# Accumulating matmuls in two row tiles of 64 partitions instead of one of 128

## What was changed

A unit that is not final, not walked by token half for a waiting reader (`by_half`) and has no transposes in its middle (`quarter`) takes a new order. Each 128-row step of the contraction becomes two matmuls on 64 rows each. At one time the lower 64 partitions work on one token half and the upper 64 on the other, so they write different banks; in a second turn over both pieces the roles are exchanged. A semaphore `half_rows` orders the second turn behind the first, and a wait on `piece_used` orders the first turn behind the unit before it.

```diff
-                if not final:
+                if not final and not by_half and quarter is None:
+                    pieces = []
+                    for turn in range(2):
+                        for n in range(2):
+                            if turn == 0:
+                                pieces.append(open_piece(n, 512))
+                            h, l = pieces[n]
+                            if turn == 0 and not first:
+                                pe.wait_ge(piece_used, S.at(2 * (S.u - 1) + n + 1, "u", 2))
+                            if turn == 1:
+                                pe.wait_ge(half_rows, S.at(S.g - 1 + n, "g"))
+                            cs = slice(n * 512, n * 512 + 512)
+                            for i in range(k_n):
+                                for x_, w_ in ((a_hi, h), (a_hi, l), (a_lo, h)):
+                                    for half in range(2):
+                                        a = half ^ turn
+                                        rows = slice(64 * half, 64 * half + 64)
+                                        last = mm(acc[:, a, cs], x_[rows, at + i, P * a:P * a + P], w_[rows, i, :],
+                                                  start=first and turn == 0 and i == 0 and x_ is a_hi and w_ is h, stop=False)
+                            if turn == 0:
+                                last.then_inc(half_rows, 1)
+                                S.g += 1
+                            else:
+                                close(last)
+                elif not final:
                     for n in range(2):
                         h, l = open_piece(n, 512)
```

More of the change, by code:

```diff
@@ L446, in build_program @@
         released = sem("released")
+        half_rows = sem("half_rows")
         WARM = hid_both[:, 0, 0, 0:P].bitcast(F32)
@@ L974, in step @@
                     mul_b(4, first, False)
-                mlp_walk(pe, S, FFN1_CHUNKS, {"u": 4, "p": 4, "c": 2}, lambda: first_unit("F"), step,
+                mlp_walk(pe, S, FFN1_CHUNKS, {"u": 4, "p": 4, "c": 2, "g": 4}, lambda: first_unit("F"), step,
                          lambda: mul_b(4, False, True))
@@ L981, in step @@
                     mul_b(2, first, False)
-                mlp_walk(pe, S, FFN2_CHUNKS, {"u": 4, "p": 4, "c": 2}, lambda: first_unit("F"), step,
+                mlp_walk(pe, S, FFN2_CHUNKS, {"u": 4, "p": 4, "c": 2, "g": 4}, lambda: first_unit("F"), step,
                          lambda: mul_b(2, False, True))
```

## The computation

```python
def squared_relu_mlp(xn, w1, w2):
    h = jax.nn.relu(xn @ w1)
    return (h * h) @ w2                     # 4096 -> 1024: w2 is touched

# retention_mixer
    return (jax.nn.silu(g) * y) @ w_out     # 2048 -> 1024: w_out is touched in part

# hybrid_layer
    x = x + merged @ w_o                    # 1024 -> 1024: half of w_o is touched
    gate, up = jnp.split(h2 @ w_gu, [D_FF_2], axis=-1)
    return x + (jax.nn.silu(gate) * up) @ w_down   # 2816 -> 1024: w_down is touched
```

## Baseline

| what | value |
|---|---|
| median of 3 runs | 2346.31 us |
| the profiled execution, its own time | 2348.27 us |
| its span | 2346.5 us |
| TensorE busy (matmuls) | 2317.8 us, 99% |
| VectorE busy | 1571.9 us, 67% |
| ScalarE busy | 1215.9 us, 52% |
| DMA of 434 MB | 185 GB/s on average |

### Its profile

One profiled execution on the slowest core, in us unless ns is written; L12 is line 12 of the kernel. 1 busy time (PEld: TensorE's weight loads), 2 busy tenths in 40 slices (PEclk: granted clock), 3 DMA queues, 4 the chain that ended last, 5 costly groups with the idle time before them and its releaser, 6 DMA issues.

```text
span 2346.5 us, 31261 instructions
## 1 busy us (share of the span) xinstructions
PE 2317.8 (99%) x12466; PEld 1943.3 (83%) x12466; DVE 1571.9 (67%) x1654; ACT 1215.9 (52%) x1359; POOL 85.4 (4%) x134
## 2 busy tenths in 40 slices
PE   9999999899999999999999999999999999999998
PEld 7788888788888788887788887888888887888887
DVE  7666666776567765686576567867656667677565
ACT  6545435464456744464454356544644656446444
POOL 0000030200000000000000001000000000000000
PEclk9999999999999999999999999999999999999999
DMA  7454655734444355545454444445454544444543
GB/s 273 181 178 173 252 198 189 217 123 188 189 177 156 136 200 214 198 171 188 179 202 180 188 188 175 163 163 210 171 199 176 217 180 171 163 182 180 203 171 142
DMA packets 72137, 434.23 MB, mean 185 GB/s; under 512 B 11680, under 2 KB 12000, under 8 KB 26464
## 3 DMA queue, kind: packets, MB, share of 16 engines
q1 hardware_dynamic: 59760, 400.83, 44.8%
q0 software_dynamic: 12272, 31.91, 4.6%
HBM read 430.73 MB, written 6.16 MB: 186 GB/s over the span
## 4 chain that ended last, share of the span: by engine, by line
PE 93%; DVE 3%; ACT 1%; DMA 1%; issue 1%; SPq 0%; POOL 0%; DVEq 0%; ACTq 0%; POOLq 0%
PE pair L818 22%; PE pair L821 11%; PE acc L789 10%; PE acc L790 10%; PE acc L791 10%; PE pair L789 6%; PE pair L791 5%; PE pair L790 5%; PE pair L830 4%; PE pair L831 2%; DVE w_lo L1977 1%; PE pair L1049 1%; PE pair L964 1%; PE pair L866 1%; PE acc L1225 1%
## 5 line engine op out<-in xcount | busy, mean ns | idle before, releaser
L1977 DVE TENSOR_TENSOR w_lo<-raw,w_hi 128x2048 fp32r<-128x2048 f32 (+1 forms) x402 | 866.2, 2176 | 111.3 <-ACT w_hi L1349 107.6
L1349 ACT ACTIVATE w_hi<-raw 128x2048 fp32r<-128x2048 f32 (+1 forms) x402 | 717.5, 1806 | 52.5 <-PE acc L791 44.3
L818 PE MATMUL pair<-act,w_hi 128*128 128x512 f32 x1920 | 602.7, 395 | 0.0
L821 PEld LDWEIGHTS pair<-act,w_lo 128*128 128x128 f32 x1920 | 360.7, 188 | 84.8
L821 PE MATMUL pair<-act,w_lo 128*128 128x256 f32 x1920 | 377.2, 278 | 0.0
L789 PE MATMUL acc<-w_hi,hid 128*128 128x512 f32 x848 | 334.0, 394 | 0.0
L790 PE MATMUL acc<-w_lo,hid 128*128 128x512 f32 x848 | 330.4, 390 | 0.0
L791 PE MATMUL acc<-w_hi,hid 128*128 128x512 f32 x848 | 330.3, 389 | 0.0
L1507 ACT ACTIVATE gate<-pair 128x512 f32<-128x512 f32 x104 | 62.2, 598 | 457.6 <-PE pair L821 435.4
L818 PEld LDWEIGHTS pair<-act,w_hi 128*128 128x128 f32 x1920 | 295.5, 189 | 3.6
L2184 DVE TENSOR_TENSOR gate<-pair,gate 128x512 f32<-128x512 f32 x104 | 71.8, 690 | 255.3 <-ACT gate L1507 254.9
(11 more groups left out here) (293 smaller groups left out, 2692.1 us busy)
## 6 DMA issues: line engine op xcount, KB each, us to landing
raw<-weights SPq DMA_DIRECT2D x354, 1024.0 KB, 6.7
raw<-weights SPq DMA_DIRECT2D x52, 512.0 KB, 4.0
work<-bias_scratch POOLq DMA_DIRECT2D x32, 192.0 KB, 2.8
val<-gains POOLq DMA_DIRECT2D x11, 512.0 KB, 4.0
bias_scratch<-bias_rows POOLq DMA_DIRECT2D x4, 1024.0 KB, 19.2
hid<-u_rows POOLq DMA_DIRECT2D x20, 142.0 KB, 8.3
work<-ret_gn_w POOLq DMA_DIRECT2D x8, 256.0 KB, 5.3
work<-ret_gn_b POOLq DMA_DIRECT2D x8, 256.0 KB, 6.3
```

What stands on the lines that cost most here:

```text
L818: mm(tiles(o[:, 512 * n:512 * n + 512]), h[:, k, n * P:(n + 1) * P], both[:, :, k, :], start=k == 0, stop=False)
L821: last = mm(o[:, 512 * n:512 * n + SEQ], l[:, k, n * P:(n + 1) * P], both[:, 0, k, :], start=False, stop=k == KT - 1)
L1349: run(w_hi[slot][:, part], raw[slot][:, part], ACT.Copy).then_inc(hi_done, 1)
L1977: tt(w_lo[slot][:, part], raw[slot][:, part], w_hi[slot][:, part].bitcast(F32), ALU.subtract).then_inc(lo_done, 1)
```

## Timing with the edit

New time over old: 1.0107, so slower.

| | before | change |
|---|---|---|
| median | 2346.22 us (4 runs, 2345.94 to 2347.33) | 2371.14 us (4 runs, 2369.76 to 2374.36) |
| ratio | | 1.0107, 95% interval 1.0094 to 1.012 |
| profiled execution, own time | 2348.27 us | 2370.84 us |
| its span | 2346.5 us | 2369.0 us |
| matmuls | 12466 | 14578 (2112 more) |

A second series gave 2370.12 us beside 2346.39, ratio 1.0102 (1.0085 to 1.0119). The two series put the loss at 23.7 and 24.9 us. The forecast was 21.1.

What follows compares the result with a forecast made beforehand. TensorE, busy 99% of the span, was taken to bound the kernel. Pair steps 0, edges 21.1 and waits 0 sum to 21.1 us on the median 2346.31: 2367.4 us, 0.9% slower, range 2343 to 2385.

Steps and rivals of the forecast that it cites:

- The bound: Whole kernel: TensorE is busy 99% of the span, so its time gained or lost is the kernel's, one for one.
- How much is touched: Second-matrix units: 54 units with 2112 matmuls, 479.9 us of TensorE, become 2112 pairs on 64 rows.
- The step from pair to pair: Inside the 54 units: a pair steps at the 128-row form's 0.227 us, term 0; bounds 24 us less, 30 us more.
- the 0.014 us: Per one-pass matmul: step of 0.2273 us over the 0.2133 that 512 columns need, all that could be won.
- The edges: Into and out of row tiles, once per unit: 54 x 0.39 = 21.1 us more, bounds 20.5 to 21.6.
- The rows around the scores: Trace before the change, at existing 64-row matmuls: source of the price in and out, 0.39 and 0.38 us over.
- Waits and release: Added waits on `half_rows` and `piece_used`, first piece given back at three quarters of the unit: cost 0.
- The tiles do not take away the 0.014 us: Rival for the units' pairs: they step at 0.216 us, -3 us in sum, 2344, or 2352 with 0.22; chance 0.22.
- the load hidden by another row group: Skill rule behind the low steps: loads overlap matmuls only across row groups, so tiles hide them; low end, 24 us less.
- The cheaper edge between forms of one kind: Rival at the 108 edges: 0.2 us instead of 0.39 with steps of 0.216, sum -13 us, 2333; chance 0.10.
- Two loads: Rival inside the units: each pair pays two loads, 0.234 to 0.241 us, +14 to +30, 2382 to 2397; chance 0.17.
- Both tiles write a column a cycle at the same time: Rival, writing to PSUM: tiles writing a full column a cycle don't run at once, +450 us, 2818; chance 0.04.

Runs made afterwards that it cites:

- two_edges: The change, but with piece 0 in row tiles and piece 1 on 128 rows by turns, so two ways in and out per unit: 2396.32 us, ratio 1.0215.
- change_again: The changed kernel itself, unaltered, measured once more beside the kernel before on the same chip: 2370.12 us beside 2346.39, ratio 1.0102.

## Afterwards

### Why the prediction was right

**The bound: right.** TensorE's busy time rose by 24.9 us, the loss of the medians 24.9 and 23.7; that it is the same figure is in part chance, since the span of the profiled execution rose by 22.5.

**How much is touched: right.** 2112 more matmuls on the page, 4224 on 64 rows in 54 units.

**The step from pair to pair: right.** 0.226 to 0.227 us, against bounds of 0.216 and 0.241. It was carried over from plain float32, where tiled and whole array stepped alike. A lone tile has the same step: a second tile neither adds to the 0.014 us nor takes them away.

**The edges: the mechanism and the place right, the price a little small.** The prediction had 54 x 0.39 = 21.1 us, with bounds of 20.5 and 21.6 that the measured 23.7 and 24.9 lie above. The four long steps are there with 0.39 to 0.40. What it left out is that the matmuls behind an edge also run a little slow: in the table of the unit 0.04 us between its second and its last step, and 0.01 in the unit behind. The unit so costs 0.44 to 0.45, and 54 x 0.45 = 24.3 us. The rows around the scores hardly show this, since 4 or 8 tiled matmuls are too few for it, where the settling here takes ten steps. The rest up to the 24.9 of the first series is within what the second series leaves open.

The rule of the Trainium skill that a change of tiling mode drains TensorE ("TensorEngine Tiling (Array Packing)", section "Key Properties") agrees with all runs that cross, down to two_edges, where the number format, the accumulator and the waits stay the same at the crossing; its price here is 0.40 us for in and out. That TensorE drains is not itself seen, only the later starts.

**Waits and release: right.** The order alone gives 1.0006 (0.9997 to 1.0015), although ScalarE's wait for the pieces is 111.5 us there, as the change's 116.0: it is busy for 51% of the span, and TensorE's idle time did not grow (28.7 us before, 26.3 in the change).

**The rivals.** The tiles do not take away the 0.014 us; the load hidden by another row group, which the rule in the Trainium skill's "TensorE: Matmul & The Clock Gate" (section "Part 3: Packing small matmuls") would have given, brought nothing: the 128-row load already ran beside a matmul before. The cheaper edge between forms of one kind didn't come, and two_edges shows the full 0.40 us with the same number format on both sides. Two loads cost nothing extra, as pair and lone tile show. Both tiles write a column a cycle at the same time without hindering each other.

**What was not foreseen: the clock.** The change's profile has a short drop of it at the last retention's end as well. Busy time in two stretches of the change:

```profile
1868.00:1874.00 6.00, 4.13 (x22) 2.94 (x20) 5.59 (x9) 4.90 (x10) 0.00 (x0) 1.00 0.57 239
1874.00:1880.00 6.00, 5.45 (x17) 4.39 (x18) 4.04 (x9) 3.26 (x8) 0.00 (x0) 0.72 0.85 328
```

Again the fall follows a stretch with 1.9 us of idle TensorE. That much idle time is not enough to say when it comes, for the profile of change_again has 2.4 us of it in 6 at the same place and keeps its clock:

```profile
1870.00:1876.00 6.00, 3.58 (x19) 2.56 (x18) 5.58 (x10) 3.67 (x9) 0.00 (x0) 1.00 0.45 160
1874.00:1880.00 6.00, 4.70 (x22) 3.52 (x21) 4.29 (x10) 3.41 (x9) 0.00 (x0) 1.00 0.79 306
```

The drop added nothing to the profiled difference of 22.5 us, because the change had less of another one. The kernel before, then the change, in the convolution of the second layer:

```profile
464.00:472.00 8.00, 5.23 (x56) 2.94 (x60) 0.00 (x0) 0.00 (x0) 0.00 (x0) 0.57 0.35 76
...
468.00:472.00 4.00, 3.45 (x36) 1.87 (x40) 0.00 (x0) 0.00 (x0) 0.00 (x0) 0.57 0.15 34
```

These are 6.9 and 3.4 us at the lower level, and the change's drop at the retention is 3.4 more. The loss doesn't hang on it: change_again, without it, is 23.7 us slower than before, and three of the four runs of the first series have a mean clock of 0.998, that of the profiled execution before; the fourth, 0.997, is the slowest with 2374.36 us.

### What to carry to other kernels

Splitting a contraction of 128 rows into two row tiles of 64 buys nothing on a full array: a pair steps as the whole array does, 0.227 us for 512 columns. Each stay in row tiles costs 0.40 us for going in and out and some 0.05 behind, whether it has 12, 24 or 48 pairs, so where 64-row work is needed, count the stays, not the matmuls, and put it together. Before a second tile is brought in to hide something, look in the trace whether that something is exposed. One tile run alone tells more: here its step was the pair's and the whole array's, so the second tile restored the work that the split had halved and hid nothing.

### What the runs showed of the hardware

- A lone 64-row tile and a pair of them step alike, 0.227 us with 512 one-pass columns at the full clock, and so does the whole array.
- The step does not shrink with a stationary operand of 64 columns instead of 128 (0.230 us), and going to that form and back costs no edge.
- TensorE overlapped two tiles only where their matmuls stood close in the order: in runs of 12 for each tile some starts overlap at the crossings, and the kernel takes 2571.8 us instead of 2371.
- A stay in row tiles costs 0.40 us for the ways in and out, with one tile at work or two, and some 0.05 in slower steps behind.
- What the 0.014 us per one-pass matmul are stays open. They are neither the number of the load's columns nor something that a second tile hides.
